# Weight casts in six padded pieces, one DMA transpose for both heads in blocks 0 to 7, and the last attention branch moved ahead

**Profiler page.** One profiled execution on the slowest core, in us unless ns is written; L12 is line 12 of the kernel. 1 busy time (PEld: TensorE's weight loads), 2 busy tenths in 40 slices (PEclk: granted clock), 3 DMA queues, 4 the chain that ended last, 5 costly groups with the idle time before them and its releaser, 6 DMA issues.

```text
span 2167.0 us, 34430 instructions; the slowest of 8 cores (2148.8 to 2167.0 us)
## 1 busy us (share of the span) xinstructions
PE 1954.7 (90%) x12360; PEld 891.6 (41%) x12360; DVE 1230.6 (57%) x1241; ACT 775.5 (36%) x1285; POOL 652.9 (30%) x415
## 2 busy tenths in 40 slices
PE   4689888899589999999998998999949999999997
PEld 1234443344244444444444444444424444444443
DVE  2357667898465433434462676999846644344355
ACT  3346654555122111111244566656513210111134
POOL 0156366677320000000001664887732000000000
PEclk9789999999799999999999999999979999999999
DMA  9745497898990835713126555977699033033013
GB/s 211 95 73 90 79 152 128 140 168 144 208 216 2 117 40 78 107 29 60 40 78 115 91 96 106 184 174 158 147 200 227 5 59 59 1 59 59 1 40 117
DMA packets 413940, 224.96 MB, mean 104 GB/s; under 512 B 328528, under 2 KB 381904, under 8 KB 413392
## 3 DMA queue, kind: packets, MB, share of 16 engines
q1 hardware_dynamic: 370368, 153.41, 32.9%
q0 software_dynamic: 43408, 69.36, 21.6%
HBM read 189.24 MB, written 35.68 MB: 104 GB/s over the span
## 4 chain that ended last, share of the span: by engine, by line
PE 80%; DMA 5%; issue 4%; SPq 4%; DVE 3%; ACT 3%; POOL 0%; DVEq 0%; ACTq 0%; POOLq 0%
PE psb L666 27%; PE psb L696 14%; PE psb L430 5%; PE psb L442 5%; PE psb L560 5%; PE psb L539 5%; PE psb L648 4%; SPq L1408 4%; PE psb L523 3%; PE psb L496 3%; PE psb L546 3%; PE psb L569 2%; DMA X<-xT 2%; PE psb L408 1%; DVE X L1077 1%
## 5 line engine op out<-in xcount | busy, mean ns | idle before, releaser
L1077 DVE TENSOR_TENSOR_SCAN X<-X,psb 128x656 f32<-128x656 f32 (+16 forms) x264 | 617.8, 2372 | 132.2 <-ACT X L867 131.7
L666 PE MATMUL psb<-H,MIX 128*128 128x512 bf16 x2816 | 617.9, 379 | 0.0
L1273 POOL TENSOR_TENSOR X<-X 128x272 bf16<-128x272 f32 (+16 forms) x198 | 389.5, 1970 | 235.7 <-DVE X L1077 170.3
L666 PEld LDWEIGHTS psb<-H,MIX 128*128 128x128 bf16 x2816 | 274.8, 98 | 330.2
L1125 DVE TENSOR_TENSOR MIX<-FB,psb 128x512 bf16<-128x512 f32 x176 | 120.7, 687 | 427.8 <-PE psb L666 426.7
L936 ACT ACTIVATE FB<-psb 128x512 f32<-128x512 f32 (+2 forms) x182 | 106.2, 584 | 706.5 <-PE psb L666 682.1
L696 PE MATMUL psb<-MIX 128*128 128x512 bf16 (+1 forms) x1584 | 318.7, 357 | 9.8 <-DVE MIX L1125 9.8
L867 ACT ACTIVATE X<-psb 128x800 f32<-128x800 f32 (+10 forms) x356 | 288.5, 834 | 68.5 <-PE psb L496 45.0
L1147 DVE TENSOR_TENSOR X<-X,psb 128x512 f32<-128x512 f32 (+1 forms) x390 | 260.3, 680 | 60.8 <-PE psb L696 59.0
L1293 POOL DMA_DIRECT2D MIX<-w_ffn_in x24 | 21.6, 907 | 674.1 <-PE psb L696 574.2
L696 PEld LDWEIGHTS psb<-MIX 128*128 128x128 bf16 x1584 | 142.7, 98 | 178.2 <-issue 13.9
(11 more groups left out here) (120 smaller groups left out, 1484.2 us busy)
## 6 DMA issues: line engine op xcount, KB each, us to landing
MIX<-w_ffn_in POOLq DMA_DIRECT2D x20, 1024.0 KB, 13.1
X<-xT SPq DMA_DIRECT2D x8, 2048.0 KB, 22.6
WB<-w_gates POOLq DMA_DIRECT2D x16, 768.0 KB, 8.5
WB<-w_gates_bf SPq DMA_DIRECT2D x16, 768.0 KB, 5.5
MIX<-w_ffn_out POOLq DMA_DIRECT2D x10, 1024.0 KB, 23.4
x_spill<-X SPq DMA_DIRECT2D x4, 2048.0 KB, 8.0
X<-x_spill SPq DMA_DIRECT2D x4, 2048.0 KB, 24.0
MIX<-merged SPq DMA_DIRECT2D x6, 1024.0 KB, 18.0
```

Source lines behind the costliest of these rows:

```text
L666: ins = e.matmul(PS(b[gu], 0, N), lhsT=MIX[:, o_:o_ + 128], rhs=H(kc, t0, t1), start=kc == 0, stop=kc == 7)
L1077: e.tensor_tensor_scan(out=left, data0=left, data1=PS(7, 0, 1, 0, nq).to_broadcast([nq, n]), initial=1.0, op0=ALU.mult, op1=ALU.add).then_ ...
L1273: e.tensor_tensor(out=weights(u, hh, nq)[:, 0:n], in0=stick(l, u, nq)[:, hh, 0:n], in1=stick(l, u, nq)[:, hh, 1:n + 1], op=ALU.subtract).t ...
```

**Starting point.**

- time, median of 3 runs: 2164.74 us (2158.35 to 2166.44)
- profiled execution, its own time: 2168.89 us
- its span, slowest core (all cores): 2167.0 us (2148.8 to 2167.0)
- TensorE matmul busy: 1954.7 us (90%)
- VectorE / ScalarE / GpSimd busy: 1230.6 / 775.5 / 652.9 us
- mean share of the 16 DMA engines, hardware / software queue: 32.9% / 21.6%
- chain that ended last: PE / DMA / sync queue (SPq): 80% / 5% / 4%
- line 1408 (the transposes) on that chain: SPq 4%

**Computes.**

```python
# D_MODEL 1024, SEQ 2048 (+16 meta tokens), DEPTH 2, 8 attention heads of 64, D_FF 2816
def stick_breaking_attention(q, k, v):
    for i in range(lp // 128):              # blocks of 128 queries against their key prefix
        z = einsum('bhqd,bhkd->bhqk', qb, kb) * scale
        log_keep = where(mask, log_sigmoid(-z), 0.0)
        log_stick = cumsum(log_keep, axis=3, reverse=True) - log_keep
        w = where(mask, exp(log_sigmoid(z) + log_stick), 0.0)
        outs.append(einsum('bhqk,bhkd->bhqd', w, vb))

def hybrid_layer(x, ...):
    h = rms_norm(x, norm1_g)
    q, k, v, u, gate_pre = split(h @ w_in, ...)
    g_pool, g_sb = split(sigmoid(gate_pre + b_gate), 2)
    a = pool_mixer(u, pool_mix, pool_scale)
    s = stick_breaking_attention(q, k, v)
    merged = g_pool * (a @ w_branch_pool) + g_sb * (s @ w_branch_sb)
    x = x + merged @ w_out
    gt, up = split(rms_norm(x, norm2_g) @ w_ffn_in, 2)
    return x + (silu(gt) * up) @ w_ffn_out
```

**Patch.** In layer 0 the casts of `w_out` (four pieces of 256 rows) and `w_branch_sb` (two pieces) are issued one behind the first unit of each of blocks 3 to 8, not all ahead of attention; layer 1's casts stay where they are, cut into the same pieces. Their targets in DRAM have rows padded by 32 elements. In blocks 0 to 7 the weights of both heads lie side by side and one transpose turns both. After attention, four outputs of tile 1 come first, then the last `att_av`, then `last_branch`, then the other four outputs; VectorE takes `last_branch` ahead of all additions of tile 1.

```diff
--- before.py
+++ after.py
@@ -109,6 +109,8 @@
 
 
 LAG = 3
+
+TWO_HEADS = 8
 
 SHARES = (0.0, 0.065, 0.2, 0.345, 0.965)
 
@@ -188,6 +190,9 @@
         spread(of(*SHARES[3:5]), late)
         return steps
 
+    def turned_with(self, u, hh):
+        return 1 if self.units[u][0] < TWO_HEADS else hh
+
     def slabs_by_unit(self):
         slabs = {self.unit_of['u', 16, None] - 2: [0], self.unit_of['mix', 4, 3] - 2: [1]}
         for k in range(2, 16):
@@ -225,8 +230,8 @@
     y_d = dt("yT", [D, SEQ], F32, kind="ExternalOutput").ap()
     xs_d = dt("x_spill", [128, 8, NT], F32, kind="Internal").ap()
     wgb_d = dt("w_gates_bf16", [DEPTH, 8, 128, GATE_N], BF16, kind="Internal").ap()
-    woutb_d = dt("w_out_bf16", [DEPTH, D, D], BF16, kind="Internal").ap()
-    wbsb_d = dt("w_branch_sb_bf16", [DEPTH, 512, D], BF16, kind="Internal").ap()
+    woutb_d = dt("w_out_bf16", [DEPTH, D, D + 32], BF16, kind="Internal").ap()
+    wbsb_d = dt("w_branch_sb_bf16", [DEPTH, 512, D + 32], BF16, kind="Internal").ap()
     mg_d = dt("merged", [128, 8, NT], BF16, kind="Internal").ap()
 
     with contextlib.ExitStack() as st:
@@ -298,8 +303,12 @@
             o = (u - len(PLANS[l].units)) % 3 * 2 * STICK_N
             return Xt[0:nq, o:o + 2 * STICK_N].rearrange("p (h c) -> p h c", h=2)
 
-        def weights(u, hh, nq):
-
+        def weights(l, u, hh, nq):
+
+            kb = PLANS[l].units[u][0]
+            if kb < TWO_HEADS:
+                o = W0 + (u + 1) % 2 * W_N
+                return Xt[0:nq, o:o + W_N // 2].bitcast(BF16)[:, 128 * (kb + 1) * hh:128 * (kb + 1) * (hh + 1)]
             if u % 2 == 0 and hh == 1:
                 return FB[0:nq, 2 * WT_N:2 * WT_N + W_N]
             o = W0 + ((u + 1) % 2 * 2 + hh) * (W_N // 2)
@@ -307,6 +316,9 @@
 
         def wt(u, hh, kbs, nq):
 
+            if kbs <= TWO_HEADS:
+                o = (u + 1) % 2 * WT_N + hh * kbs * nq
+                return FB[:, o:o + kbs * nq].rearrange("p (k t) -> p k t", t=nq)
             o = (u + 1) % 2 * WT_N + hh * (WT_N // 2)
             return FB[:, o:o + kbs * nq].rearrange("p (k t) -> p k t", t=nq)
 
@@ -512,7 +524,7 @@
                 kb, hp = PLANS[l].units[u]
                 nq = KB[kb][1] - KB[kb][0]
                 pe.wait_ge(act_done, ('v', l, kb))
-                for hh in range(2):
+                for hh in {PLANS[l].turned_with(u, hh) for hh in range(2)}:
                     pe.wait_ge(w_turned[u % 2][hh], (l, u, hh))
                 bank(4)
                 for n in range(kb + 1):
@@ -624,7 +636,7 @@
                 pe.wait_ge(wbs_in, l)
                 pe.wait_ge(act_done, ('o', l, len(PLANS[l].units) - 1))
                 for n in range(8):
-                    b = next_bank(('bs', l, n))
+                    b = next_bank(('bs', l, n), (5, 6, 7, 4)[n % 4])
                     for c in range(4):
                         o_ = WBS0 + c * 1024 + n * 128
                         ins = e.matmul(PS(b, 0, t1 - t0), lhsT=FB[:, o_:o_ + 128], rhs=mixv(Q0, c, t0, t1),
@@ -632,17 +644,15 @@
                     ins.then_inc(*mm_done.event(('bs', l, n, 4)))
                     freed_by[b] = (dve_done, ('bs', l, n, 4))
 
-            def out_proj(l, i):
+            def out_proj(l, i, outputs=range(8), banks=None):
                 t0, t1 = TT[i]
                 if i < 4:
                     pe.wait_ge(mg_in[i], l)
                 else:
                     pe.wait_ge(pool_done, ('mg', l, 7, 4))
-                for n in range(8):
-                    if i == 1 and n == 7:
-                        att_av(l, len(PLANS[l].units) - 1)
+                for n in outputs:
                     pe.wait_ge(out_in[n // 2], ('out', l, n // 2))
-                    b = next_bank(('out', l, i, n), (0, 1, 2, 3, 5, 6, 7, 4)[n] if i == 1 else None)
+                    b = next_bank(('out', l, i, n), banks[n % 4] if banks else None)
                     for kc in range(8):
                         o_ = n // 4 * 4096 + kc * 512 + n % 4 * 128
                         ins = e.matmul(PS(b, 0, t1 - t0), lhsT=WB[:, o_:o_ + 128], rhs=MG(kc, i),
@@ -752,9 +762,11 @@
                     for kb in range(5):
                         proj_tok(l, kb, 'v')
                 attention(l)
-                out_proj(l, 1)
+                out_proj(l, 1, range(4), (0, 1, 2, 3))
+                att_av(l, len(PLANS[l].units) - 1)
+                last_branch(l)
+                out_proj(l, 1, range(4, 8), (5, 6, 7, 4))
                 turn[0] = 0
-                last_branch(l)
                 for i in PLANS[l].tiles[1:]:
                     out_proj(l, i)
                     norm_sums(l, PLANS[l].prev[i], ('n1', l))
@@ -1182,11 +1194,10 @@
                     e.memset(FB[:, 2 * WT_N:2 * WT_N + W_N], 0.0)
                     after_ffn(l - 1, 4, range(8))
                 attention(l)
+                last_branch(l)
                 for i in PLANS[l].tiles:
                     out_proj(l, i)
-                    if i == 1:
-                        last_branch(l)
-                    else:
+                    if i != 1:
                         if i == 2:
 
                             dve.wait_ge(pool_done, ('mg', l, 7, 4))
@@ -1226,15 +1237,16 @@
                             in_=wg_d[l, n0:n1].rearrange("n p (a c) -> (n p a) c", c=512)
                             ).then_inc(*cast_done[n0 // 2].event(('gates', l, n0), 16))
 
-            def cast_out(l):
-                e.dma_start(out=woutb_d[l].rearrange("k (a c) -> (k a) c", c=512),
-                            in_=wout_d[l].rearrange("k (a c) -> (k a) c", c=512)
-                            ).then_inc(*cast_done[4].event(('out', l), 16))
-
-            def cast_branch(l):
-                e.dma_start(out=wbsb_d[l].rearrange("k (a c) -> (k a) c", c=512),
-                            in_=wbs_d[l].rearrange("k (a c) -> (k a) c", c=512)
-                            ).then_inc(*cast_done[5].event(('sb', l), 16))
+            def cast_rows(l, piece):
+
+                if piece < 4:
+                    r0 = 256 * piece
+                    e.dma_start(out=woutb_d[l, r0:r0 + 256, 0:D], in_=wout_d[l, r0:r0 + 256, :]
+                                ).then_inc(*cast_done[4].event(('out', l, piece), 16))
+                else:
+                    r0 = 256 * (piece - 4)
+                    e.dma_start(out=wbsb_d[l, r0:r0 + 256, 0:D], in_=wbs_d[l, r0:r0 + 256, :]
+                                ).then_inc(*cast_done[5].event(('sb', l, piece), 16))
 
             def add_halves(l, n, i):
 
@@ -1269,13 +1281,16 @@
 
                         pool.wait_ge(dve_done, ('left', l, u, hh))
                         if u >= 2:
-                            pool.wait_ge(w_turned[u % 2][hh], (l, u - 2, hh))
-                        e.tensor_tensor(out=weights(u, hh, nq)[:, 0:n], in0=stick(l, u, nq)[:, hh, 0:n],
+                            with_ = plan.turned_with(u - 2, hh)
+                            pool.wait_ge(w_turned[u % 2][with_], (l, u - 2, with_))
+                        e.tensor_tensor(out=weights(l, u, hh, nq)[:, 0:n], in0=stick(l, u, nq)[:, hh, 0:n],
                                         in1=stick(l, u, nq)[:, hh, 1:n + 1],
                                         op=ALU.subtract).then_inc(*pool_done.event(('w', l, u, hh)))
                     for k in slabs.get(u, []):
                         if (l, k) < FIRST_READ:
                             load_gate_slab(l, k)
+                    if l == 0 and hp == 0 and 3 <= kb < 9:
+                        cast_rows(0, kb - 3)
 
             def last_merge(l):
                 kept = PLANS[l].kept
@@ -1311,9 +1326,6 @@
                     pool.wait_ge(x_in[4], 'x')
                 load_in_slab(l, 1536, WB[:, 4096:8192], 2, 'u')
                 load_pmx(l)
-                if l == 0:
-                    cast_out(0)
-                    cast_branch(0)
                 if l > 0:
 
                     e.dma_start(out=CST[:, 576:576 + NBAND], in_=cst_d[:, 576:NCST]).then_inc(*cst_in.event(('bands', l), 16))
@@ -1331,8 +1343,8 @@
                         cast_gates(l + 1, 4 * j - 8, 4 * j - 6)
                         cast_gates(l + 1, 4 * j - 6, 4 * j - 4)
                     if l + 1 < DEPTH and j == 4:
-                        cast_out(l + 1)
-                        cast_branch(l + 1)
+                        for piece in range(6):
+                            cast_rows(l + 1, piece)
 
 
         @block.sync
@@ -1362,7 +1374,7 @@
             def load_out_part(l, part):
 
                 if part == 0:
-                    sp.wait_ge(cast_done[4], ('out', l))
+                    sp.wait_ge(cast_done[4], ('out', l, 3))
                     sp.wait_ge(mm_done, ('bs', l, 7, 3))
                     sp.wait_ge(pool_done, ('mg', l) + PLANS[l].kept[-1])
                 c0 = 256 * part
@@ -1404,8 +1416,17 @@
                             for kind, a, b in PLANS[l].unit_fills(u, 1):
                                 if kind in ('gb', 'gm') and b < 4:
```

(15 more changed lines are left out.)

**After the run.** The edit cost 0.54% of the run time.

The kernel with the whole change takes 2177.34 us (median of 16 runs), the kernel before 2164.73 us (16 runs); the ratio is 1.0054 with a 95% interval of 1.0038 to 1.0070. It is slower by about 0.5%.

A forecast was written before the change was run, and what follows sets the result against it. TensorE was taken to set the pace of nearly the whole kernel, so only its waits could give time back. Terms: -13 - 7 - 4 - 4 + 5 = -23 us, so 2142 us, 8 times in 10 between 2128 and 2157 us.

The forecast's parts named there:

- The strongest way to the other side: Every cast piece holds up the transposes by 6 us, 36 us in all against 28 gained: about 2173 us; slower: 0.05.
- The early casts: Start of layer 0: with the casts gone from ahead of the first transpose, 13 us are taken off.
- the term for giving it back: Six cast pieces fall where TensorE is full; late transposes and a late gate slab may cost 5 us.
- The single transposes: First blocks of attention: one transpose for two heads halves issue time, taking off 7 us in layer 0, 4 in layer 1.
- The hand-over: Attention to output projection: the branch begins without waiting for X's reload, saving 4 us in layer 1, 0 in layer 0.

**Why the prediction was wrong.**

The forecast was about 2142 us, 23 us less than before; measured were 2177 us, 13 us more.

**The step that failed: the sum had no term for a stall of the DMAs that the parts bring only together.** This is the main cause of the outcome. With one transpose for both heads in blocks 0 to 7 and the branch moved ahead, and the casts as before, the kernel took 2143.61 us (ratio 0.9905, 0.9874 to 0.9935). This is near the forecast by luck: the forecast counts 8 us for the casts, which this kernel lacks, and by the forecast's own terms it would be at 2150 us. With four tiny casts added to GpSimd's queue ahead of attention, 184 KB in all that nothing needs, the ratio was 1.0052 (1.0011 to 1.0093), 32 us more, as with the whole change (1.0054). In both slow kernels one transpose in block 15 of layer 0 is 22 to 23 us in its issue on core 4, its packets of 256 bytes take 12 times as long (0.24 for 0.02 us) for over 20 us, and seven of the eight cores need 4 to 26 us more than the 80.3 us that every core needs without the stall from the first scan of block 15 to the last scan of layer 0. The time is set by the slowest core, and in four of the five kernels that stall the slowest core of the profiled execution was the one that had lost most there; in that of the whole change cores 6 and 7 came last, by a lower clock told below. Putting the casts back ahead of attention (ratio 1.0058) or leaving their rows unpadded (1.0048) did not help, and the addresses alone did no harm (0.9915). The whole change issues six casts in layer 0 where there were two, and those four additional DMAs, together with 32 transposes fewer on the sync queue, are what every kernel with the stall has. Neither alone had it: with only the casts changed every core took 80.3 us, and with only the transposes changed too.

**The strongest way to the other side, as I had named it, was not what happened.** I had written that each piece might hold up the transposes beside it, 36 us in all, ending at 2173 us. The time was near, the mechanism was not: the stall came some 250 us after the last piece, and it stayed with all pieces ahead of attention. The pieces did hold up transposes, but with only the casts changed this came to 12 us over all six and not 36.

**The early casts, 13 us: the first gain was real, the term for giving it back was mis-sized.** The forecast took 13 us off because the first transpose would no longer wait behind the casts, and gave 5 us back because the pieces fall where TensorE is full. The first transpose landed after 4.31 us, for 16.49 us before, and with only the casts changed block 2 began 13 us earlier. But by block 8 the lead was 1 us: TensorE had gaps of 5 of 50 us where it had none, the transposes beside the pieces landed after 3.2 to 3.8 us for 2.6 to 2.8 us, and the kernel measured 1.0014 (0.9997 to 1.0032). So 12 us went back and not 5. A transfer moved away from a wait into a full stretch kept its cost there.

**The single transposes, 11 us: right.** The forecast took 7 us off in layer 0 and 4 us in layer 1. Alone, one transpose for both heads in blocks 0 to 7 gave a ratio of 0.9953 (0.9931 to 0.9974), which is 10 us; in the median core block 8 of layer 0 began 9 us earlier and the same blocks of layer 1 took 4.7 us less.

**The hand-over, 4 us in layer 1 and none in layer 0: right, but with a risk that I did not see.** The forecast let the last branch begin before the reload of X. Beside the single transposes the moved branch took the ratio from 0.9953 to 0.9905, which is 10 us. Of that, the median core shows 4.2 us from the last scan of layer 1 to the end (576.1 to 571.9 us) and 1.0 us from layer 0's last scan to layer 1's first (619.5 to 618.5 us); the rest I can't place. But with only the branch moved the kernel measured 1.0047 (1.0000 to 1.0094): in its profiled execution two cores ran at a granted clock of 0.81 from 575 and 586 to 735 us, right behind the hand-over, and ended 18 and 29 us later than the median of the other six. Cores 6 and 7 of the whole change, the two slowest of its profiled execution, had the same behind layer 1's hand-over, from 1606 to 1769 us. Core 6 (window, length, busy time of TensorE, its weight loads, VectorE, ScalarE and GpSimd, granted clock, DMA share, GB/s):

```profile
1580.00:1640.00 60.00, 50.43 (x248) 23.20 (x254) 17.41 (x27) 9.47 (x17) 18.57 (x15) 0.80 0.95 251
1640.00:1680.00 40.00, 39.73 (x151) 16.56 (x153) 24.53 (x38) 14.23 (x27) 0.00 (x0) 0.81 0.77 110
```

TensorE had waited for the last transposes, for 20 us of it at a clock of 0.50, before it was in full work again. But every core of that execution had such a stretch of 20 to 27 us there, so the wait alone does not bring the 0.81. The Trainium skill, "TensorE: Matmul & The Clock Gate", Part 1, names a limiter that holds the array at 13/16 of its clock, which is 0.81; the trace agrees with that level. The page has a whole die at it at once; here two cores of a die had it and the other two of that die did not.

The clock means of the executions behind the ratios tell more than the profiled one. Both cores of a neighbouring pair (0 and 1, 2 and 3, and so on) are at 0.956 or below in five of the seven executions with only the branch moved, in three of the 15 of the whole change, in two of the eight of the whole change with layer 0's casts put back ahead of attention, and in none of the 28 of the other four kernels with the moved branch. In the 66 of kernels with the branch where it was (46 of them of the kernel before, timed beside the others) there is none. So the low clock, about 20 us for the cores that have it, came only with the moved branch and not always; why is open. It is not the main cause: without those three executions the median of the whole change is still 2177 us.

**What stays open** is the mechanism of the stall. Shown is that four more DMAs on the software queue bring it, and that on core 4 it starts at the same transpose in each of the five kernels, number 118 of the sync queue with 26 issued by GpSimd; in the stall-free kernels either the number was 150 or GpSimd had issued 22. That the two counts must meet is argued and not shown: there are only two values of each, other numbers (25 or 27 DMAs, another number of blocks with one transpose) were not tried, and one core of the kernel with the tiny casts stalled from number 110 on, with 24 issued.

**What to carry to other kernels.**

Time parts of a change one by one and in pairs before adding up their forecasts: here the casts, the single transposes and the branch alone measured +0.1%, -0.5% and +0.5%, the last two together -1.0%, and all three +0.5%. When cores that do the same work drift apart, compare the same program point on each core, since the slowest sets the time and a mean or a single core hides it. And take a DMA out of a wait only if the stretch that it goes to has room in the DMA queues and gaps on the engine that bounds it.

**What the runs showed of the hardware.**

- Four more DMAs of 46 KB on average on the software queue, issued some 380 us earlier, made the DMAs slow for over 20 us on seven of the eight cores, in a kernel with one transpose for both heads in blocks 0 to 7. On core 4 of the whole change 256-byte packets went from 0.019 to 0.238 us and the longest 6 KB packet of the software queue from 2.4 to 8.1 us, and in all five kernels with the stall one transpose's issue from under 8 us to 19 to 24 us on that core. Cores with even numbers were hit more: from the first scan of block 15 to the last of layer 0 they took 4 to 13 us longer in the mean than those with odd numbers, in each of the five kernels; single cores differ (in the whole change core 2 lost nothing).
- A transpose issued behind the two casts of 4 and 2 MB, whose packets are of 32 KB, landed after 16.5 us; with the casts moved away the first one landed after 4.3 us.
- Two cores of one die were granted 0.81 of the clock for 150 to 163 us while the other two of that die were not (cores 4 and 5 with only the branch moved, cores 6 and 7 of the whole change); the first two ended 18 and 29 us later than the other cores' median.
